# Head transposes and key-norm spreads of a two-block layer kernel: from a stage of their own behind the projection into the projection's jobs

## The chip, the cores and the metric

The kernel runs on one core of a Trainium2 chip. The metric is the device time of one execution in microseconds. One execution was profiled by the hardware; every time in the rows below is from its trace and counts from its first instruction.

## What is computed

A first block (two attention kinds, normed and projected) feeds a second one, which the change touches. There the hidden rows of 512 latent and 256 context tokens are projected once into attention heads and into the streams of an RWKV-7 mixer. All data are float32.

```python
def second_block(x, ...):
    h_lat = modulate(layer_norm(x), sh1, sc1)
    h_ctx = modulate(layer_norm(ctx), mc[0], mc[1])
    mix_l, mix_c = token_mixer(h_lat, h_ctx, w_in, ...)
    ...

def token_mixer(h_lat, h_ctx, w_in, ...):
    q_l, k_l, v_l, rw_l = jnp.split(h_lat @ w_in, ATT_CUTS, axis=-1)
    q_c, k_c, v_c, rw_c = jnp.split(h_ctx @ w_in, ATT_CUTS, axis=-1)
    q_l = apply_axial_rope(head_rms_norm(to_heads(q_l, 8), q_gain), cos, sin)
    k_l = apply_axial_rope(head_rms_norm(to_heads(k_l, 2), k_gain), cos, sin)
    k_c = head_rms_norm(to_heads(k_c, 2), k_gain)
    att_l = gqa_attend(q_l, [k_l, k_c], [v_l, v_c])
    ... rwkv_inputs(token_shift(rw, tshift_mu)) for context and latent, scan, output, @ w_out

def token_shift(p, mu):
    pad = jnp.pad(p, ((0, 0), (1, 1), (0, 0)))
    return p + (0.5 * (pad[:, :-2] + pad[:, 2:]) - p) * mu

def rwkv_inputs(rw, ...):
    r, k, v, wl, al, gl = jnp.split(rw, RWKV_CUTS, axis=-1)
    g = jax.nn.sigmoid(gl) @ gate_up
    kk = to_heads(k * k_k, 8)
    kk = kk / jnp.maximum(jnp.sqrt(jnp.sum(kk * kk, -1, keepdims=True)), L2_EPS)
    wt = jnp.tanh(wl)
    ...
```

Behind the mixer come an output projection, a router and 16 experts.

## The kernel before

The program is one instruction stream for each engine, ordered by semaphores. The stages follow each other: three attention stages (FOX, MLA, GQA) with projections ahead of them, then the RWKV scan, the output projection, the routing and the experts. Between stages stands `phase_end`: an engine drains, counts `phase_left` up and waits until all four have.

**The second projection (PROJ2).** The table `JOBS` gives the order of PE's work: six jobs `gkv` (keys and values of attention, one for each 128 tokens), four `gq` (queries), fourteen `rw` (128 channels each of the RWKV streams, 512 latent columns and, in jobs 4 to 12, 256 context columns) and one `kksum`. A job writes one of four slots of two PSUM banks, slot n mod 4, and names the engine that empties it: "a" is ScalarE, "d" VectorE. PE (`jobs_pe`) waits before job n until job n - 4 is emptied. ScalarE copies an `rw` job to `raw`, POOL adds the two neighbours (L2849), VectorE makes the token shift of it (L2516, L2531, L2532). Behind the shifts of jobs 2 to 7 VectorE norms and rotates one tile of heads (`head_tile`, counted in `qk_roped`), behind those of jobs 4 to 7 it makes `kkT` and its square `kksq`. The job `kksum` (L798) adds the squares over each head's 64 channels: a matmul with the constant `headsum` gives 8 rows of 768 tokens, accumulated over four channel groups j. ScalarE takes the root into `kkn` (8 partitions), VectorE, behind shift 12, the maximum (L2547) and the reciprocal (L2548).

**The stage behind it (QTURN).** After the last job PE waits for all four slots and works off a list of its own. `turn_heads(t)`, for each of six token tiles, transposes the 128 key columns (L1823) and from tile 2 on the four pairs of query heads (L1826). ScalarE copies the keys into `gkD` (L2050) and query heads 0 to 3 into `gqT` (L2054), VectorE query heads 4 to 7 (L2562). `spread_norms(j)` spreads the 8 rows of inverse norms over the 128 channels of group j (L1835, one matmul of 512 and one of 256 columns, held operand of 8 rows), and VectorE multiplies `kkT[:, j]` by it (L2553). ScalarE then takes the sigmoid of `gl` (L2059) and the tanh of `wal` (L2060). Then all engines pass `phase_end`.

**Attention (GQA).** `att_pe` goes through 16 pairs of heads: scores (L590, two halves of 384 keys, one from partitions 0 to 63, one from 64 to 127), transposes of the probabilities (L612), values (L631), and a transpose of the scale (L634). VectorE takes the maxima (L684), ScalarE the exponentials (L653), POOL writes the scales (L708), once it has loaded the constants of the scan (L2853 to L2856, waited for at L2858).

## Time and profile before

| | |
|---|---|
| median of 3 runs | 1527.08 us (1525.13 to 1528.58) |
| the profiled execution, its own time | 1523.7 us |
| its span, first to last instruction | 1521.9 us |
| mean granted clock of TensorE in it | 0.976 of full |
| PE busy / DVE / ACT / POOL | 1419.3 / 759.4 / 411.8 / 207.3 us |
| HBM traffic | 276.63 MB read, 6.29 MB written |

The rows below come from five views. The page sums an execution up. The chain follows the work that ended last back from the end. A timeline lists an engine's instructions in order of time, merged where they are alike, with the idle time before them and what ended it. Windows give each engine's busy time in a stretch and the granted clock of TensorE, where 1.00 is 2.4 GHz and 0.5 is 1.2 GHz; a value between is a mean over both. A float32 matmul leaves two records, so "x8" are four matmuls.

### The profile page before, as it was taken

To read this page: it belongs to the slowest core of one execution; us is meant where nothing else is said; L and a number is where in the kernel's file an instruction comes from. 1 tells how busy PE (TensorE), PEld (TensorE's weight loads), DVE (VectorE), ACT (ScalarE), POOL (GpSimd) and SP (SyncE) were. 2 spreads that over 40 slices of the span, in tenths; PEclk is the share of its full clock that TensorE was granted. 3 is DMA by queue.
4 is the path that set the end of the run, shared out by engine and by line. 5 is a ranking of instruction groups with operands and counts; after the bars stand their busy time and mean duration, and the time that the engine had idled before them with its cause. 6 is when DMAs were issued, how large, how long until landed. Compare 5 with 4: busy or idle time off the path is not lost.

```text
span 1521.9 us, 31900 instructions
## 1 busy us (share of the span) xinstructions
PE 1419.3 (93%) x14011; PEld 820.5 (54%) x14011; DVE 759.4 (50%) x1444; ACT 411.8 (27%) x906; POOL 207.3 (14%) x233
## 2 busy tenths in 40 slices
PE   7999999999999998978899998998999999889897
PEld 4546566764645555757788887565333333223332
DVE  5987546555234827756666776664122232132124
ACT  3220054632110005544455554222100110000102
POOL 1200013100001111023234434021000000000001
PEclk9999999999999998989999999998999999999998
DMA  8576330500411111000000000646999999999994
GB/s 292 177 258 226 134 125 8 177 2 33 172 46 56 56 55 56 1 2 4 4 4 4 4 5 4 248 197 261 428 428 428 426 427 427 428 427 428 427 428 179
DMA packets 51595, 285.00 MB, mean 187 GB/s; under 512 B 4216, under 2 KB 7544, under 8 KB 38016
## 3 DMA queue, kind: packets, MB, share of 16 engines
q1 hardware_dynamic: 48032, 270.41, 44.1%
q0 software_dynamic: 2704, 10.18, 1.9%
q8 instruction: 111, 1.82, 0.5%
q10 hardware_dynamic: 720, 2.36, 0.4%
q14 instruction: 28, 0.23, 0.0%
HBM read 276.63 MB, written 6.29 MB: 186 GB/s over the span
## 4 chain that ended last, share of the span: by engine, by line
PE 70%; DMA 9%; issue 9%; DVE 8%; ACT 3%; POOL 1%; SPq 0%; DVEq 0%; ACTq 0%; POOLq 0%
PE PS L1426 11%; PE PS L766 7%; PE PS L1179 6%; DMA ring<-exp_w_up 5%; PE PS L1472 4%; PE PS L1856 4%; PE PS L1797 4%; PE PS L631 4%; PE PS L612 3%; DMA arena<-exp_w_up 3%; PE PS L596 3%; PE PS L1197 2%; PE PS L1490 2%; PE PS L734 2%; PE PS L728 2%
## 5 line engine op out<-in xcount | busy, mean ns | idle before, releaser
L1426 PE MATMUL PS<-arena 128*64 128x512 f32 x272 | 122.9, 600 | 9.8 <-issue 5.1
L814 PE MATMUL PS<-arena,ring 128*128 128x512 f32 (+1 forms) x368 | 127.6, 508 | 0.0
L1428 PE MATMUL PS<-arena 128*64 128x512 f32 x272 | 123.0, 601 | 0.0
L766 PE MATMUL PS<-ring,arena 128*128 128x512 f32 (+1 forms) x256 | 109.1, 583 | 1.9 <-ACT arena L1949 1.9
L1179 PE MATMUL PS<-arena 64*64 64x64 f32 x3776 | 92.8, 225 | 12.5 <-DVE arena L1558 3.9
L1426 PE MATMUL PS<-ring,arena 128*64 128x512 f32 x208 | 94.3, 602 | 8.8 <-DMA ring<-exp_w_up 6.2
L2240 ACT ACTIVATE arena<-PS 64x512 f32<-64x512 f32 x32 | 18.9, 590 | 305.5 <-PE PS L1428 290.5
L814 PEld LDWEIGHTS PS<-arena,ring 128*128 128x128 f32 x368 | 69.4, 189 | 58.2 <-issue 54.3
L2693 DVE TENSOR_TENSOR arena<-PS,arena 64x512 f32<-64x512 f32 x32 | 22.1, 689 | 152.2 <-PE PS L1474 152.0
L684 DVE TENSOR_REDUCE arena<-PS 128x1 f32<-128x768 f32 (+4 forms) x96 | 62.6, 655 | 65.5 <-PE PS L599 23.4
L2764 DVE TENSOR_TENSOR arena<-arena,PS 64x512 f32<-64x512 f32 x32 | 33.3, 1045 | 122.7 <-ACT arena L2240 122.7
L1428 PE MATMUL PS<-ring,arena 128*64 128x512 f32 x208 | 94.4, 602 | 0.0
L1179 PEld LDWEIGHTS PS<-arena 64*64 64x64 f32 x3776 | 78.2, 136 | 26.6 <-issue 8.5
L2355 DVE SCALAR_TENSOR_TENSOR arena<-ring,arena 128x512 f32<-128x512 f32 x112 | 84.3, 752 | 4.0
L865 ACT ACTIVATE arena<-PS 128x512 f32<-128x512 f32 (+3 forms) x56 | 25.0, 478 | 223.1 <-PE PS L814 112.6
L1426 PEld LDWEIGHTS PS<-arena 128*64 128x64 f32 x272 | 36.1, 138 | 85.2 <-issue 84.6
L766 PEld LDWEIGHTS PS<-ring,arena 128*128 128x128 f32 x256 | 48.6, 193 | 55.6 <-issue 54.9
L653 ACT ACTIVATE arena<-PS,arena 128x768 f32<-128x768 f32 (+4 forms) x96 | 63.5, 662 | 55.5 <-DVE arena L684 53.7
L1474 PE MATMUL PS<-arena 128*64 128x512 f32 x176 | 77.8, 594 | 0.0
L1472 PE MATMUL PS<-arena 128*64 128x512 f32 x176 | 77.8, 594 | 0.0
L1426 PEld LDWEIGHTS PS<-ring,arena 128*64 128x64 f32 x208 | 27.7, 139 | 67.0 <-issue 66.6
L1490 PE MATMUL PS<-arena 128*128 128x512 f32 x112 | 54.0, 618 | 10.5 <-DVE arena L2693 10.5
(406 smaller groups left out, 2720.4 us busy)
## 6 DMA issues: line engine op xcount, KB each, us to landing
arena<-exp_w_down SPq DMA_DIRECT2D x21, 2048.0 KB, 33.3
arena<-exp_w_gate SPq DMA_DIRECT2D x17, 2048.0 KB, 30.9
arena<-exp_w_up SPq DMA_DIRECT2D x17, 2048.0 KB, 35.4
ring<-exp_w_gate SPq DMA_DIRECT2D x13, 2048.0 KB, 35.0
ring<-exp_w_up SPq DMA_DIRECT2D x13, 2048.0 KB, 39.5
ring<-w_ada SPq DMA_DIRECT2D x12, 2048.0 KB, 12.9
ring<-exp_w_down SPq DMA_DIRECT2D x10, 2048.0 KB, 26.5
ring<-w_in SPq DMA_DIRECT2D x9, 2048.0 KB, 7.9
```

The lines of the kernel that those rows point to most:

```text
L631: pe.matmul(bank(7, 0, P, (64 * r, 64 * r + 64)), v, probTs[kind][:, G % 2, r, c * P:c * P + P], start=(c == 0), stop=(c == nk - 1))
L653: act.activation(probs[kind][:, G % 2, r, 0:att_width(kind, qt)], att_scores(kind, qt, r), ACT.Exp, bias=nbias[:, m:m + 1], accum_out=rsum ...
L684: dve.tensor_reduce(nbias[:, m:m + 1], att_scores(kind, qt, r), AX, ALU.max, negate=True)\
L766: mm = pe.matmul(bank(A, 0, n, (0, rows)), xT[:, k, first + i * P:first + i * P + rows], u[:, k, :], start=(k == 0), stop=(k == KT - 1))
L814: mm = pe.matmul(bank(b, 0, n), u[:, k, (i % 4) * P:(i % 4) * P + P], hT[:, k, t0:t0 + n], start=(k == 0), stop=(k == KT - 1))
L1179: mm = pe.matmul(PS[i * 64:i * 64 + 64, lo:lo + 64], lhs(d, j, q), rhs(d, j, q), start=clear == "each" or clear == "bank" and (at, i) not ...
L1426: pe.matmul(bank(c, 0, 512, (0, 64)), x, unit(u)[:, k, c * 512:c * 512 + 512], start=(n == 0 and k == 0), stop=(n == 1 and k == 3))
L1428: mm = pe.matmul(bank(c, 0, 512, (64, 128)), x, unit(u + 1)[:, k, c * 512:c * 512 + 512], start=(n == 0 and k == 0), stop=(n == 1 and k == 3))
L1472: pe.matmul(bank(b, 0, 512, (0, 64)), hidT[:, f, :], rows[:, 0:512], start=(f == 0), stop=(f == 7))
L1474: mm = pe.matmul(bank(b, 0, 512, (64, 128)), hidT[:, f, :], rows[:, 512:1024], start=(f == 0), stop=(f == 7))
L1490: pe.matmul(bank(6 + i % 2), hotT[:, p % 2, t * P:t * P + P], yp[:, n * 512:n * 512 + 512], start=True, stop=True).then_inc(sem("scattered ...
L2355: ins = dve.scalar_tensor_tensor(out=row, in0=u[:, k, :], scalar=csil[:, k, v:v + 1], in1=row, op0=ALU.mult, op1=ALU.add)
```

## The change

The stage QTURN and its barrier go. Its PE work becomes jobs of PROJ2, with slots like the others: `turn` 0 and 1 behind `rw` 4 and 5, `kksum` behind `rw` 9 (it was behind 10), `turn` 2 to 5 behind `kksum` and `rw` 10, 11, 12, and four `kkspread` jobs. ScalarE empties a `turn` alone (eight query heads, four copies); VectorE empties a `kkspread` in one product. `kksum` now writes 104 rows: the two norms of channel group j lie at rows 32 j + 2 j and the one after, each group in a strip of 32 rows. A `kkspread` job holds two matmuls, for groups 0 and 1 or 2 and 3, which read 8 rows each of two different strips and write the slot's two banks: jobs 0 and 1 over 512 columns, 2 and 3 over 256. The shift of `rw` 13 moves into attention's second step on VectorE. ScalarE makes the tanh of `gl` / 2 and of `wal` before pair 3, and POOL turns the first into the sigmoid behind its last scale. PE waits for the last jobs but `rw` 13 and goes on to the scores without a barrier. The squares now lie in `gqT`, whose life begins earlier; every later count of `phase_left` is one lower.

```diff
-                  ("headsum", 32),
+                  ("headsum", 110),
...
-JOBS += [(PROJ2, "rw", _i, "a") for _i in range(11)] + [(PROJ2, "kksum", 0, "a")]
-JOBS += [(PROJ2, "rw", _i, "a") for _i in range(11, 14)]
+for _i in range(14):
+    JOBS.append((PROJ2, "rw", _i, "a"))
+    if _i in (4, 5):
+        JOBS.append((PROJ2, "turn", _i - 4, "a"))
+    if _i == 9:
+        JOBS.append((PROJ2, "kksum", 0, "a"))
+    if 9 <= _i < 13:
+        JOBS.append((PROJ2, "turn", _i - 7, "a"))
+    if 10 <= _i < 13:
+        JOBS.append((PROJ2, "kkspread", _i - 10, "d"))
+    if _i == 12:
+        JOBS.append((PROJ2, "kkspread", 3, "d"))
...
             for i in range(PAIRS + 3):
+                if i == 1 and last_shift:
+                    last_shift(13)
...
-                        mm = pe.matmul(bank(b, 0, n, (0, 8)), C("headsum", j * 8, 8), kk_sq(j)[:, t0:t0 + n],
+                        mm = pe.matmul(bank(b, 0, n, (0, 104)), C("headsum", 6 - 2 * j, 104), kk_sq(j)[:, t0:t0 + n],
                                        start=(j == 0), stop=(j == 3))
+            elif name == "turn":
+                pe.wait_ge(sem("qk_roped"), i + 1)
+                mm = pe.transpose(bank(A, 0, P), gkv[:, i, 0:P], ident)
+                if i >= 2:
+                    for j in range(4):
+                        mm = pe.transpose(bank(B, j * P, P), qn(i - 2)[:, j * P:j * P + P], ident)
+            elif name == "kkspread":
+                pe.wait_ge(*after("kkn_ready"))
+                t0, n = (0, 512) if i < 2 else (512, 256)
+                for q in range(2):
+                    j = 2 * (i % 2) + q
+                    rows = (32 * j, 32 * j + 8)
+                    mm = pe.matmul(bank(A + q, 0, n), C("headspread", j * P, P, rows), kkn[rows[0]:rows[1], t0:t0 + n],
+                                   start=True, stop=True)
...
             jobs_pe(pe, PROJ2, needs_hT)
-            for n in range(len(JOBS) - 4, len(JOBS)):
-                pe.wait_ge(sem("slot_act"), emptied(n)[1])
...
-            for t in range(4):
-                turn_heads(t)
-            for j in range(2):
-                spread_norms(j)
-            for t in range(4, 6):
-                turn_heads(t)
-            for j in range(2, 4):
-                spread_norms(j)
-            phase_end(pe)
+            for n in range(len(JOBS) - 4, len(JOBS) - 1):
+                e, c = emptied(n)
+                pe.wait_ge(sem("slot_dve" if e == "d" else "slot_act"), c)
             att_pe(pe, "gqa")
...
-            act.activation(gl[:, 0:512], gl[:, 0:512], ACT.Sigmoid).then_inc(sem("wal_ready"), 1)
-            act.activation(wal[0:64, :], wal[0:64, :], ACT.Tanh).then_inc(sem("wal_ready"), 1)
-            phase_end(act)
-            att_act(act, "gqa")
+            def low_rank_roots(i):
+
+                if i == 3:
+                    act.wait_ge(sem("shifted"), 14)
+                    act.activation(gl[:, 0:512], gl[:, 0:512], ACT.Tanh, scale=0.5).then_inc(sem("gl_tanh"), 1)
+                    act.activation(wal[0:64, :], wal[0:64, :], ACT.Tanh)
+            att_act(act, "gqa", low_rank_roots)
...
+            def normed_keys(i):
+
+                n = [n for n, job in enumerate(JOBS) if job[1:3] == ("kkspread", i)][0]
+                dve.wait_ge(sem("job_done"), n + 1)
+                t0, width = (0, 512) if i < 2 else (512, 256)
+                keys = kkT[:, 2 * (i % 2):2 * (i % 2) + 2, t0:t0 + width]
+                spread = PS[:, 2 * slot_of(n) * BANK:2 * slot_of(n) * BANK + 2 * BANK].rearrange("p (b n) -> p b n", b=2)[:, :, 0:width]
+                dve.tensor_tensor(keys, keys, spread, ALU.mult).then_inc(sem("slot_dve"), 1)
...
+                if i == 9:
+                    dve.wait_ge(sem("slot_act"), emptied([n for n, j in enumerate(JOBS) if j[1] == "kksum"][0])[1])
+                    link(dve.tensor_scalar(kkn[0:104, :], kkn[0:104, :], L2_EPS, None, ALU.max))
+                    dve.reciprocal(kkn[0:104, :], kkn[0:104, :]).then_inc(stage("kkn_ready"), 1)
+                if 10 <= i < 13:
+                    normed_keys(i - 10)
                 if i == 12:
-                    dve.wait_ge(sem("slot_act"), emptied([n for n, j in enumerate(JOBS) if j[1] == "kksum"][0])[1])
-                    link(dve.tensor_scalar(kkn[0:8, :], kkn[0:8, :], L2_EPS, None, ALU.max))
-                    dve.reciprocal(kkn[0:8, :], kkn[0:8, :]).then_inc(stage("kkn_ready"), 1)
+                    normed_keys(3)
...
             att_pool(pool, "gqa", None)
+            pool.wait_ge(sem("gl_tanh"), 1)
+            pool.tensor_scalar(gl[:, 0:512], gl[:, 0:512], 0.5, 0.5, ALU.mult, ALU.add)
```

On PE, from the last row jobs to the first scores, the order before was this (L814 a row job's matmuls, L1823 and L1826 transposes, L1835 spreads, L590 scores):

```order
L814 MATMUL PS<-arena,ring 128x512 x8
L1823 MATMUL PS<-arena 128x128 x3
L1826 MATMUL PS<-arena 128x128 x4
L1823 MATMUL PS<-arena 128x128
L1826 MATMUL PS<-arena 128x128 x4
L1835 MATMUL PS<-arena 128x512
L1835 MATMUL PS<-arena 128x256
```

Behind these come the other spreads and turns and then the scores. In the changed kernel the same place, from row job 12 on, reads as follows (L842 a row job, L816 and L819 a turn, L826 spreads, L600 scores):

```order
L842 MATMUL PS<-arena,ring 128x512 x8
L842 MATMUL PS<-arena,ring 128x256 x8
L816 MATMUL PS<-arena 128x128
L819 MATMUL PS<-arena 128x128 x4
L826 MATMUL PS<-arena 128x256 x4
L842 MATMUL PS<-arena,ring 128x512 x8
L600 MATMUL PS<-arena 128x384 x8
```

The last turn and the last two spread jobs now stand ahead of row job 13, and the scores stand right behind it.

On VectorE, from the maximum and reciprocal of the norms to attention's maxima, it was this before (L2547 maximum, L2548 reciprocal, L2516 and L2532 the shift, L2562 query heads, L2553 normed keys, L684 attention's maxima):

```order
L2547 TENSOR_SCALAR arena<-arena 8x768
L2548 RECIPROCAL arena<-arena 8x768
L2516 SCALAR_TENSOR_TENSOR arena<-arena 128x512
L2532 SCALAR_TENSOR_TENSOR arena<-arena 128x512
L2562 TENSOR_SCALAR arena<-PS 64x4x128 x4
L2553 TENSOR_TENSOR arena<-arena,PS 128x768 x2
L2562 TENSOR_SCALAR arena<-PS 64x4x128 x4
L2553 TENSOR_TENSOR arena<-arena,PS 128x768 x2
L2570 TENSOR_SCALAR arena<-arena 128x4
L2571 TENSOR_SCALAR arena<-arena 128x4
L684 TENSOR_REDUCE arena<-PS 128x1 x4
```

In the changed kernel, from the shift of row job 12 on (L2523, L2538, L2539 a shift, L2514 normed keys, L698 maxima):

```order
L2523 SCALAR_TENSOR_TENSOR arena<-arena 128x770
L2538 SCALAR_TENSOR_TENSOR arena<-arena 128x256
L2539 SCALAR_TENSOR_TENSOR arena<-arena 128x512
L2514 TENSOR_TENSOR arena<-arena,PS 128x2x256 x2
L2564 TENSOR_SCALAR arena<-arena 128x4
L2565 TENSOR_SCALAR arena<-arena 128x4
L698 TENSOR_REDUCE arena<-PS 128x1 x2
L2523 SCALAR_TENSOR_TENSOR arena<-arena 128x512
L2539 SCALAR_TENSOR_TENSOR arena<-arena 128x512
L698 TENSOR_REDUCE arena<-PS 128x1 x2
```

The maximum and the reciprocal have gone ahead of three row jobs, the copies of query heads are gone from this engine, and the last shift stands between the maxima of the first and of the second pair.

## Rows read from the trace of the kernel before

**Rows 1.** The page, part 1: busy time, share of the span, instructions.

```profile
PE 1419.3 (93%) x14011; PEld 820.5 (54%) x14011; DVE 759.4 (50%) x1444; ACT 411.8 (27%) x906; POOL 207.3 (14%) x233
```

**Rows 2.** The chain that ended last, 566 to 600 us: start, length, what.

```profile
571.66 4.95 DVE arena L2548
...
576.66 3.43 PE PS L1835 x8
...
582.41 5.43 PE PS L1835 x8
...
587.86 0.95 DVE arena L2553
...
588.91 1.67 PE PS L590 x4
...
593.98 1.80 PE PS L590 x8
```

**Rows 3.** Timeline of PE, three stretches: start, length, line, operation, count, idle before.

```profile
272.18 3.70 PE L1775 MATMUL PS<-arena 128*96 128x128 f32 x32
...
540.24 5.33 PE L798 MATMUL PS<-arena 128*8 128x512 f32 x16
545.50 27.77 PE L814 MATMUL PS<-arena,ring 128*128 128x512 f32 x80
...
575.21 0.30 PE L1823 MATMUL PS<-arena 128*128 128x128 f32 x1 [0.63 <-ACT arena L2050]
...
575.79 0.30 PE L1823 MATMUL PS<-arena 128*128 128x128 f32 x1
...
601.90 1.56 PE L590 MATMUL PS<-arena 64*128 64x384 f32 x8
```

**Rows 4.** Windows: busy time of PE, PEld, DVE, ACT, POOL, then PEclk, DMA.

```profile
271.00:275.00 4.00, 4.00 (x38) 3.36 (x35) 3.79 (x9) 2.91 (x7) 0.00 (x0) 1.00 0.30 92
275.00:279.00 4.00, 2.42 (x17) 1.94 (x15) 2.03 (x6) 1.63 (x6) 2.06 (x3) 0.93 1.05 402
279.00:283.00 4.00, 4.00 (x26) 3.55 (x26) 2.18 (x8) 2.71 (x11) 0.80 (x2) 0.65 1.03 385
195.00:199.00 4.00, 2.04 (x11) 1.72 (x10) 1.00 (x4) 2.59 (x7) 0.00 (x0) 0.69 0.98 354
199.00:203.00 4.00, 4.00 (x23) 3.16 (x22) 1.71 (x7) 2.19 (x8) 0.81 (x2) 0.50 1.05 397
572.00:576.00 4.00, 2.48 (x12) 1.17 (x12) 4.00 (x1) 1.72 (x6) 1.04 (x1) 1.00 0.00 0
576.00:580.00 4.00, 3.87 (x13) 1.83 (x11) 3.89 (x6) 3.33 (x8) 0.00 (x0) 0.85 0.00 0
600.00:610.00 10.00, 10.00 (x101) 7.30 (x100) 6.96 (x13) 5.91 (x15) 0.59 (x2) 1.00 0.01 2
```

**Rows 5.** Timeline of DVE (VectorE), 558 to 606 us.

```profile
569.02 0.96 DVE L2516 SCALAR_TENSOR_TENSOR arena<-arena 128x770 f32<-128x770 f32 x1 [8.17 <-POOL arena L2849]
...
570.42 0.75 DVE L2532 SCALAR_TENSOR_TENSOR arena<-arena 128x512 f32<-128x512 f32 x1
...
580.83 1.82 DVE L2553 TENSOR_TENSOR arena<-arena,PS 128x768 f32<-128x768 f32 x2
```

**Rows 6.** Timeline of ACT (ScalarE), 558 to 606 us.

```profile
566.45 0.87 ACT L865 ACTIVATE arena<-PS 128x256 f32<-128x256 f32 x2 [9.45 <-PE PS L814]
...
576.55 1.19 ACT L2054 ACTIVATE arena<-PS 64x512 f32<-64x512 f32 x2
...
586.64 0.83 ACT L2060 ACTIVATE arena<-arena 64x768 f32<-64x768 f32 x1
591.64 1.28 ACT L653 ACT_TABLE_LOAD   x1 [4.17 <-DVE arena L684]
```

**Rows 7.** Timeline of POOL (GpSimd), 558 to 606 us.

```profile
590.36 0.58 POOL L2855 DMA_DIRECT2D arena<-consts  x1
...
598.56 0.39 POOL L2858 TENSOR_SCALAR halves<-arena 128x64 bf16<-128x64 f32 x1 [7.06 <-DMA arena<-consts]
```

More of the change, by code:

```diff
@@ L635, in att_pe, with att_act @@
                     mm.then_inc(sem("pair_done"), 1)
-        def att_act(act, kind):
+        def att_act(act, kind, between=None):
             for i in range(PAIRS + 3):
+                if between:
+                    between(i)
                 if i >= 3:
@@ L929, in job_empty @@
             if name == "kksum":
-                return e.activation(kkn[0:8, :], PS[0:8, A * BANK:A * BANK + TOK2], ACT.Sqrt)
+                return e.activation(kkn[0:104, :], PS[0:104, A * BANK:A * BANK + TOK2], ACT.Sqrt)
+            if name == "turn":
+                half = i // 3 * 64
+                for gg in range(2):
+                    ins = e.activation(gkD[half:half + 64, gg, i % 3 * P:i % 3 * P + P], bank(A, 0, P, (gg * 64, gg * 64 + 64)),
+                                       ACT.Copy)
+                if i >= 2:
+                    for lo in (0, 64):
+                        for gg in range(2):
+                            ins = e.activation(gqT[lo:lo + 64, 4 * gg:4 * gg + 4, (i - 2) * P:(i - 1) * P],
+                                               bank(B, 0, 512, (64 * gg, 64 * gg + 64)).rearrange("p (j t) -> p j t", j=4),
+                                               ACT.Copy, scale=GQA_SCALE)
+                return ins
             if name == "gq":
@@ L1083, in kk_sq @@
         def kk_sq(j):
-            return T("kksq", j * TOK2, TOK2)
+            return T("gqT", j * TOK2, TOK2)
         def rep2(ap, n):
@@ L2043, in _ @@
             jobs_empty(act, "a", PROJ2, last_hT)
-            for t in range(6):
-                act.wait_ge(sem("qk_turned"), t + 1)
-                b = t % 2
-                half = t // 3 * 64
-                for gg in range(2):
-                    ins = act.activation(gkD[half:half + 64, gg, t % 3 * P:t % 3 * P + P],
-                                         bank(b, 0, P, (gg * 64, gg * 64 + 64)), ACT.Copy)
-                if t >= 2:
-                    for lo in (0, 64):
-                        ins = act.activation(gqT[lo:lo + 64, 0:4, (t - 2) * P:(t - 1) * P],
-                                             bank(2 + b, 0, 512, (0, 64)).rearrange("p (j t) -> p j t", j=4),
-                                             ACT.Copy, scale=GQA_SCALE)
-                ins.then_inc(sem("qkT_ready"), 1)
-            act.wait_ge(sem("shifted"), 14)
-            act.activation(gl[:, 0:512], gl[:, 0:512], ACT.Sigmoid).then_inc(sem("wal_ready"), 1)
-            act.activation(wal[0:64, :], wal[0:64, :], ACT.Tanh).then_inc(sem("wal_ready"), 1)
-            phase_end(act)
-            att_act(act, "gqa")
+            def low_rank_roots(i):
[4 more added lines that the diff above has]
+            att_act(act, "gqa", low_rank_roots)
             phase_end(act)
@@ L2507, in head_tile, with shifted_rows @@
                 dve.wait_ge(sem("qk_roped"), t + 1)
-            for i in range(14):
+            def normed_keys(i):
[5 more added lines that the diff above has]
+                dve.tensor_tensor(keys, keys, spread, ALU.mult).then_inc(sem("slot_dve"), 1)
+            def shifted_rows(i):
                 latent_only = i < 4 or i == 13
@@ L2533, in _ @@
                     .then_inc(sem("shifted"), 1)
+            for i in range(13):
+                shifted_rows(i)
                 if i == 1:
```

60 lines of the change are left out of this document (10 added, 50 removed).

## The prediction, made before the change was run

> **What bounds the kernel now.** I read the page first, then the chain of work that ended last over the stage that the change touches, then the granted clock there, then each engine in order of time. The page says that PE is busy for 93% of the span [rows 1], so a gain has to come from a place where PE waits or runs slowly. The chain shows such a place right behind the second projection. It runs through VectorE's reciprocal of the key norms (4.95 us), then through PE's spreads and transposes, the last normalised keys (0.95) and the barrier into the first scores [rows 2]. The projection's last matmul ends at 545.50 + 27.77 = 573.27 [rows 3] and the first scores start at 588.91 [rows 2]. Those 15.6 us hold work for PE of about half that length at full speed. The rest is idle time and a low clock: of 572 to 576 PE is busy for 2.48 of 4 us, and in the next 4 us the mean granted clock falls to 0.85 [rows 4]. From there on it is at 0.5, that is 1.2 GHz. The eight spreads cost the same number of streamed columns in two halves, yet the first half takes 3.43 us and the second 5.43 [rows 2].
>
> **The price of the moved PE work.** The six turns hold 22 transposes. A turn of five starts 0.58 us before the next one (575.21 and 575.79, [rows 3]), so four turns of five and two turns of one cost 4 x 0.58 + 2 x 0.12 = 2.6 us. The spreads stream 4 x (512 + 256) = 3072 columns. The sum of squares streams 3072 as well and took 5.33 us at full clock [rows 3], so spreads that run one behind the other cost 5.3. But now the two spreads of a job read rows 0 to 8 and 32 to 40 (or 64 to 72 and 96 to 104) and write two banks. The nearest row for such pairs is that of attention's scores, whose two halves read partitions 0 to 63 and 64 to 127: four matmuls of 384 columns, 1536 in all, took 1.56 us (601.90, [rows 3]), where the price above gives 2.67. That is a factor of 0.58. I take it, since it is the only row with two row groups side by side: 5.33 x 0.58 = 3.1 us, with 5.3 as the other end.
>
> The Trainium skill, "TensorE: Matmul & The Clock Gate", Part 3, says the same of small matmuls in different strips of 32 rows, and measured 3.07 times for four at once. If all four strips of the last two jobs overlapped fully, an estimate from that page would take another half microsecond off.
>
> **Where attention starts.** The turns and spreads now stand between projection jobs, so the last projection matmul ends at 573.27 + 2.6 + 3.1 = 579.0, and the first scores stand right behind it with no barrier. Against 588.91 that is **9.9 us** earlier. I take 0.3 back for ten more job changes on PE. This holds only if nothing else is late, so each cover is worked out here:
> - VectorE. Row job 12 ends on PE 6.9 us ahead of the projection's end, at 566.3 (the last three row jobs stream 16,384 columns in 27.77 us, and the last of them 4096). VectorE ended its shift at 570.42 + 0.75 = 571.2 [rows 5], 4.9 later. Now it has no reciprocal behind it but two products of 512 columns; products of 768 took 0.91 each [rows 5], so at most 1.8. That makes 6.7 at most. PE, behind the same job, has a turn (0.58), the last two spread jobs (1.0) and row job 13 (6.9), so 8.5. The cover is 1.8 us. If it is gone, each microsecond more is a microsecond later.
> - ScalarE empties row job 12 in 0.87 and turn 5 with four copies of about 0.6 and two smaller ones [rows 6], under 4.5 us in all against the same 8.5. The copies of the second four heads, now ScalarE's, are hidden here.
> - The inverse norms. The sum of squares now runs one row job earlier. Behind it come the root over 768 columns (about 0.9, as the copies of 768 [rows 6]), the maximum (0.5) and the reciprocal (4.95 [rows 2]), 6.4 in all. The root and the reciprocal go over 104 partitions where it was 8, which adds no column. PE has a turn, row job 10 (10.4) and a turn before the first spread needs them, 11.5. Cover 5 us.
> - Row job 13's shift, now behind attention's first two maxima, is at most the 2.2 us of a full shift [rows 5]. VectorE waits about 2.7 us for the second pair of scores at that place (below), so it is hidden.
> - POOL issues its four loads behind its last neighbour sum. The constants needed 8.2 us from issue (590.36) to the first instruction that waited for them (598.56) [rows 7]. Now the third load is issued at about 579.0 + 2.6 (a copy and a neighbour sum, from 566.45 [rows 6] to 569.02 [rows 5]) + 1.2 (two issues of 0.6 [rows 7]) = 582.8, and POOL's first scale is there 8.2 + 0.7 later, at 591.7. PE's need for it, just before 601.9 [rows 3] in the kernel before, moves up by 9.6 and the 0.8 below, to 591.3, and less with a fall of the clock. Uncovered that is 0.4 us at most, and I cost it at nothing.
> - The two tanh instructions stand before pair 3 on ScalarE, 0.83 for the larger [rows 6], 1.5 together. Between 600 and 610 ScalarE is busy for 5.91 of 10 [rows 4], so 1.9 us are free in a pair's 4.7. The 78 more columns of constants and POOL's last step on the gate come far from any wait, and I cost them at nothing. A table for exp is still loaded at the first pair (1.28 [rows 6]); the load that goes is that of the sigmoid, which was done before the barrier opened.
>
> **The first pair.** Its first scores ran at half clock, 1.67 us on the chain [rows 2], where at full clock its two matmuls are half of the 1.56 of four. That gives about **0.8 us** more.
>
> **The clock at the start of attention.** This term is the uncertain one. From the first scores to the second scores there were 593.98 - 588.91 = 5.07 us [rows 2]; now 4.2, of which PE works 1.56 and stands for 2.7. In the two earlier attention stages the clock fell behind such a gap: at the second one PE was busy for 2.42 of 4 us, and the clock was then below full for (1 - 0.93) x 8 + (1 - 0.65) x 8 = 3.4 us at half; at the first it was busy for 2.04 of 4, and at half for 6.5 us or more [rows 4]. The kernel before was spared this, because its fall came earlier and had passed by 593. Half clock for 3.4 us costs PE 1.7 us of work, for 6.5 it costs 3.3, and no fall costs nothing. I take **1.7 us** lost, since a single gap with the work then dense behind it is nearer to the second attention stage.
>
> **Sum.** -9.9 + 0.3 - 0.8 + 1.7 = -8.7 us. The profiled execution took 1523.7 us, so it gives 1515.0. The median of the three runs shown is 1527.1, 3.4 above it, and the forecast for the median is 1527.1 - 8.7 = **1518.4 us**. Later stages follow through the same barriers and start as much earlier. About 3 us (0.2%) is what a measurement of this kernel can tell from no change.
>
> **Rivals.**
> - *The spreads do not pair, or the clock stays down longer at the start of attention.* Unpaired spreads cost 2.2 us more, a fall as at the first attention 1.6 more. Either gives 1520.0 to 1520.6, both 1522.2. For it speaks that the rows of 8 partitions have no parallel run in this trace. Against it, the pairs of 64. Chance 0.21.
> - *A wait takes the barrier's place, and there is hardly a gain.* The place is the last product of the keys on VectorE, which attention's scores wait for in the same banks. It decides once VectorE is later than its 1.8 us of cover, and has eaten the gain (down to 3 us) once it is 7.5 us later than worked out. VectorE had no such delay in the same jobs before. The time would be about 1526. Chance 0.07.
> - *The spreads pull the clock down inside the projection, and it gets slower.* The spreads stream 8 rows, and in the kernel before the clock stayed at half through all of the second half of them, though PE had no gap there [rows 2]. If each of the three places with spreads brought on a fall as long as at the first attention, 3.3 us of work each, the loss would be 9.9, and with 3.3 at attention's own start the sum is -9.9 + 0.3 - 0.8 + 9.9 + 3.3 = +2.8, so 1529.9, and unpaired spreads make it 1532. It decides where the falls together cost more than 10.4 us. Against it: each place now lasts about 1.0 us of spreads between jobs of 7 to 10 us at full rate, and the transposes beside it hold the clock. In the stage before the second attention, 32 transposes ran for 3.70 us on end [rows 3] while the clock was at 1.00 from 271 to 275 [rows 4]. Chance 0.05.
>
> The Trainium skill has a rule against the change here, on the same page ("TensorE: Matmul & The Clock Gate", Part 4): the full clock does not engage for transposes. By that rule the three places would each be low for 1.6 us, not 1.0, and the slower rival (1529.9) would deserve perhaps three times its chance. The 3.70 us of transposes at full clock disagree, so I leave the chance where the rows put it.
>
> **How the numbers follow.** The forecast with its spread (clock term 0 to 3.3, spreads 2.7 to 3.5) has 0.67 and runs from 1516 to 1521. The first rival reaches to 1522.2. Runs of the kernel before differ by 3.4 us, so I widen by 2 at either end: 1514.0 to 1524.2, which leaves out the last two rivals and a little of the rest. Faster by over 3 us: 0.67 + 0.20 = 0.87. Within 3 us: 0.07 and 0.01 from the first rival, 0.08. Slower: 0.05.
>
> **What would show it.** Right: the first attention scores start within half a microsecond of the projection's last matmul, near 579; the paired spreads of 512 columns take about 1 us a job; PE has no idle time between the projection's jobs, and its clock is 1.00 up to the scores; then there is a gap of under 3 us and a dip of the clock for 3 to 4 us. Wrong: PE waits for VectorE before the first scores or before the first spread, a spread job of two times 512 columns takes 1.7 us, or the granted clock falls between 530 and 579. A gain under 5 us with attention starting at 579 would mean that the lost time lies in the clock behind it.

## The result, and the profile after

The changed kernel took a median of 1513.94 us (8 runs, 1511.18 to 1518.56), the kernel before, on the same chip, 1525.62 (8 runs, 1522.18 to 1529.23). The ratio is 0.9929 with a 95% interval of 0.9913 to 0.9945: 10.8 us less by the ratio, 11.7 by the medians. The profiled execution took 1513.3 us with a span of 1511.5 (before: 1523.7 and 1521.9), at a mean granted clock of 0.982 (0.976). The forecast was 1518.4, the range 1514.0 to 1524.2: the sign is right, and the time lies 0.06 us under the low end of the range. The forecast started from a median before of 1527.1; with the ratio applied to that, the time would be 1516.2, inside the range.

The page, part 1, against [rows 1]:

```profile
PE 1409.9 (93%) x14011; PEld 816.4 (54%) x14011; DVE 755.2 (50%) x1436; ACT 413.9 (27%) x913; POOL 208.2 (14%) x234
```

PE is busy for 9.4 us less, almost the whole gain of the span (10.4): the same number of instructions, 14011, done in less time. Timeline of PE, the last jobs of the projection and the start of attention (L842 row jobs, L816 and L819 turns, L826 spreads, L600 scores, L644 transpose of the scale):

```profile
547.08 0.27 PE L816 MATMUL PS<-arena 128*128 128x128 f32 x1
547.19 0.60 PE L819 MATMUL PS<-arena 128*128 128x128 f32 x4
547.72 1.13 PE L826 MATMUL PS<-arena 8*128 8x512 f32 x4
548.78 10.59 PE L842 MATMUL PS<-arena,ring 128*128 128x512 f32 x32
...
571.96 0.71 PE L826 MATMUL PS<-arena 8*128 8x256 f32 x8
572.60 7.13 PE L842 MATMUL PS<-arena,ring 128*128 128x512 f32 x16
579.67 1.56 PE L600 MATMUL PS<-arena 64*128 64x384 f32 x8
583.15 1.80 PE L600 MATMUL PS<-arena 64*128 64x384 f32 x8 [1.92 <-ACT arena L665]
...
592.06 0.33 PE L644 MATMUL PS<-arena 128*128 128x128 f32 x1 [1.19 <-POOL arena L722]
```

Nothing stands between the jobs, and the first scores follow the last row job without idle time (in these rows a start may lie a little ahead of the end before it: 547.19 against 547.08 + 0.27; so prices are taken from start to start). They start at 579.67, where [rows 2] had 588.91. A spread job takes 1.06 us (547.72 to the next job's start at 548.78), and the last two jobs together 0.64 (571.96 to 572.60). Windows, with the columns of [rows 4]:

```profile
548.00:580.00 32.00, 32.00 (x108) 17.10 (x108) 9.93 (x15) 10.85 (x24) 4.41 (x3) 1.00 0.18 66
580.00:584.00 4.00, 2.08 (x12) 0.69 (x8) 3.17 (x4) 3.53 (x6) 3.32 (x5) 1.00 0.31 85
584.00:588.00 4.00, 4.00 (x27) 2.32 (x26) 3.81 (x6) 2.36 (x5) 0.00 (x0) 1.00 1.01 332
```

PE works for all of 32.00 us at a clock of 1.00. Then comes one gap (2.08 of 4 us busy), and the clock does not fall behind it: in [rows 4] it was 0.85, as the mean of 576 to 580. What follows is in the other engines. VectorE:

```profile
537.85 4.95 DVE L2558 RECIPROCAL arena<-arena 104x768 f32<-104x768 f32 x1
...
576.16 1.28 DVE L2514 TENSOR_TENSOR arena<-arena,PS 128x512 f32<-128x512 f32 x2
...
580.63 1.82 DVE L698 TENSOR_REDUCE arena<-PS 128x1 f32<-128x768 f32 x2 [3.04 <-PE PS L600]
582.37 0.68 DVE L2523 SCALAR_TENSOR_TENSOR arena<-arena 128x512 f32<-128x512 f32 x1
583.09 0.75 DVE L2539 SCALAR_TENSOR_TENSOR arena<-arena 128x512 f32<-128x512 f32 x1
584.11 1.84 DVE L698 TENSOR_REDUCE arena<-PS 128x1 f32<-128x768 f32 x2 [0.27 <-PE PS L600]
```

The reciprocal ends at 542.80, 4.9 us ahead of the first spread; the last key products at 577.44, 2.2 us ahead of the scores; the shift of row job 13 lies between the maxima of two pairs, and VectorE waits another 0.27 us behind it for the second scores. ScalarE at attention's first pair:

```profile
579.77 0.60 ACT L893 ACTIVATE arena<-PS 128x512 f32<-128x512 f32 x1 [4.30 <-PE PS L842]
580.81 1.28 ACT L665 ACT_TABLE_LOAD   x1 [0.43 <-ACT arena L893]
582.10 0.90 ACT L665 ACTIVATE arena<-PS,arena 128x768 f32<-128x768 f32 x1
```

The table load stands ahead of the exponential as in [rows 6], but now it runs *beside* the first maximum (580.63) and no longer behind it. POOL:

```profile
582.68 0.59 POOL L2848 DMA_DIRECT2D arena<-consts  x1
...
591.26 0.39 POOL L2851 TENSOR_SCALAR halves<-arena 128x64 bf16<-128x64 f32 x1 [7.45 <-DMA arena<-consts]
591.71 0.52 POOL L722 COPY arena<-arena 128x128 f32<-128x128 f32 x2
```

The first instruction that waits for the constants starts 8.6 us after their issue, and PE's first scale transpose (592.06) waits 1.19 us for POOL: a wait that [rows 7] did not have on PE's path.

**Where the gain lies.** This table is worked out from the timelines of every kernel profiled in this study. All times after the first column count from the first matmul of the projection (L834 here, L806 before), because that start scatters by 5 us between executions in work that no edit touches. The last column is from the first scale transpose to PE's last matmul, work that the edits hardly touch. Each row is one execution.

| kernel | start of the projection | first scores | second scores | first scale | from there to PE's end |
|---|---|---|---|---|---|
| before | 390.09 | 198.82 | 203.89 | 211.55 | 909.77 |
| the change | 391.09 | 188.58 | 192.06 | 200.97 | 908.60 |
| again | 393.72 | 188.59 | 192.07 | 201.30 | 908.33 |
| unpaired | 394.31 | 191.81 | 195.30 | 204.54 | 911.37 |
| barrier | 390.12 | 190.64 | 194.97 | 204.18 | 907.19 |
| turns_last | 393.63 | 200.35 | 204.08 | 212.26 | 911.12 |
| scales_first | 391.06 | 188.57 | 192.05 | 199.70 | 905.39 |
| scales_warm | 394.85 | 188.58 | 191.58 | 199.34 | 904.93 |
| fill | 392.12 | 188.57 | 192.05 | 200.36 | 906.09 |
| all_three | 391.63 | 188.57 | 191.98 | 199.63 | 909.70 |
| shift_before | 389.42 | 188.58 | 194.12 | 203.35 | 907.42 |
| spreads_last | 389.58 | 190.22 | 193.94 | 203.78 | 908.20 |

The stage itself gained 10.58 us: 10.24 up to the first scores, 1.59 more up to the second, and 1.25 given back up to the first scale. Its own parts repeat to 0.02 us between executions of equal code (188.57 to 188.59), while the columns at either end scatter by 5 to 6.5 us. So effects of 1 to 3 us are read from the trace here, and the medians only say which side.

### The profile page after: what moved, and what is told of

Same layout as the page of the kernel before. It is cut to its first block, busy times and chain, and to the rows that moved or that the text cites. A ratio compares the mean times of both kernels' runs of the same rounds, so it can differ in the third digit from the quotient of the medians.

```text
span 1511.5 us, 31899 instructions
## 1 busy us (share of the span) xinstructions
PE 1409.9 (93%) x14011; PEld 816.4 (54%) x14011; DVE 755.2 (50%) x1436; ACT 413.9 (27%) x913; POOL 208.2 (14%) x234
## 4 chain that ended last, share of the span: by engine, by line
PE 75%; DVE 10%; DMA 9%; ACT 3%; issue 2%; POOL 0%; SPq 0%; DVEq 0%; ACTq 0%; POOLq 0%
PE PS L1466 11%; PE PS L842 8%; PE PS L1219 7%; DMA ring<-exp_w_up 5%; PE PS L780 5%; PE PS L1512 5%; PE PS L1864 4%; PE PS L1837 4%; PE PS L641 3%; PE PS L622 3%; DMA arena<-exp_w_up 3%; PE PS L606 3%; PE PS L1237 2%; DVE arena L2352 2%; PE PS L1530 2%
## 5 line engine op out<-in xcount | busy, mean ns | idle before, releaser
L842 PE MATMUL PS<-arena,ring 128*128 128x512 f32 (+1 forms) x368 | 128.6, 510 | 0.0
L1466 PE MATMUL PS<-ring,arena 128*64 128x512 f32 x208 | 96.0, 611 | 9.4 <-DMA ring<-exp_w_up 5.9
L842 PEld LDWEIGHTS PS<-arena,ring 128*128 128x128 f32 x368 | 69.4, 190 | 59.0 <-issue 54.3
L1468 PE MATMUL PS<-ring,arena 128*64 128x512 f32 x208 | 96.1, 611 | 0.0
L698 DVE TENSOR_REDUCE arena<-PS 128x1 f32<-128x768 f32 (+4 forms) x96 | 62.5, 655 | 63.1 <-PE PS L600 22.9
```

The lines of the kernel that those rows point to most:

```text
L698: dve.tensor_reduce(nbias[:, m:m + 1], att_scores(kind, qt, r), AX, ALU.max, negate=True)\
L842: mm = pe.matmul(bank(b, 0, n), u[:, k, (i % 4) * P:(i % 4) * P + P], hT[:, k, t0:t0 + n], start=(k == 0), stop=(k == KT - 1))
L1466: pe.matmul(bank(c, 0, 512, (0, 64)), x, unit(u)[:, k, c * 512:c * 512 + 512], start=(n == 0 and k == 0), stop=(n == 1 and k == 3))
L1468: mm = pe.matmul(bank(c, 0, 512, (64, 128)), x, unit(u + 1)[:, k, c * 512:c * 512 + 512], start=(n == 0 and k == 0), stop=(n == 1 and k == 3))
```

## The experiments

Theory A: the gain comes from running turns and spreads between projection jobs, where other engines have cover and the clock holds; the barrier is a small part. Theory B: the barrier was the cost. Open beside it were the pairing, the clock at attention's start, the wait for POOL and the table load. Each ratio is against runs of the kernel before on the same chip, whose medians were 1528.21 (for again to turns_last), 1527.34 (scales_first to all_three) and 1528.67 (the last two).

### again: the change unaltered

> The changed kernel once more, for a second trace and as the yardstick of the others. My theory (A): the gain is the serial stage between projection and scores, 15.6 us before, whose PE work now lies between projection jobs; so the first scores start within 0.2 us of the projection's last matmul in this trace too, and the time is 11 to 12 us under the kernel before. Rival (C), the clock: in the first trace no fall of the clock stood behind the first scores, though I had counted 1.7 us of loss for one. If that was luck, this trace may show a stretch of 3 to 7 us at half clock between 580 and 592, and a time 2 to 3 us above the first; if PE's standing there is too short for a fall, the clock is 1.00 from 570 to 655 again.

Measured: 1514.36 us, ratio 0.9915 (0.9891 to 0.9939). PE, where the first trace had no fall of the clock:

```profile
582.31 1.56 PE L600 MATMUL PS<-arena 64*128 64x384 f32 x8
585.79 2.26 PE L600 MATMUL PS<-arena 64*128 64x384 f32 x8 [1.92 <-ACT arena L665]
587.98 2.69 PE L622 MATMUL PS<-arena 128*128 128x128 f32 x12
590.60 1.56 PE L600 MATMUL PS<-arena 64*128 64x384 f32 x8
...
595.02 0.33 PE L644 MATMUL PS<-arena 128*128 128x128 f32 x1
```

The same wait of 1.92 us stands ahead of the second scores, and this time the clock is at half for 3.4 us: the granted clock is 0.87 over 584 to 588 and 0.70 over 588 to 592, and (0.13 + 0.30) x 8 = 3.4. The second scores and two blocks behind them take 2.26 + 2.69 + 1.56 = 6.51 us, in the first trace 1.80 + 1.53 + 1.61 = 4.94: a fall costs 1.57. But the first scale no longer waits for POOL, so it comes 9.23 us behind the second scores instead of 8.91. The fall costs 0.3 net, since in the first trace a wait of PE stood where its cost falls here.

### unpaired: eight rows instead of four row groups

```diff
-                  ("headsum", 110),
+                  ("headsum", 32),
...
-                    rows = (32 * j, 32 * j + 8)
+                    rows = (0, 8)
```

Both matmuls of a job read the same 8 rows, as in the kernel before; the constants, the root, the maximum and the reciprocal go back to 8 rows with them.

> The norms summed into 8 neighbouring rows again, so that both matmuls of a spread job read the same rows 0 to 8. In the trace of the changed kernel the four spread jobs took 1.06 + 1.06 + 0.64 us. If two spreads run at a time only because they read different strips of rows, the jobs take 1.7 + 1.7 + 1.7 = 5.1 us here, the first scores start 2.3 us later, and the time is 2.3 us above the changed kernel. If the spreads are cheap because of the full clock alone, nothing changes. The rows in the root, the maximum and the reciprocal (8 for 104) should change no duration.

Measured: 1519.89 us, ratio 0.9954 (0.9935 to 0.9973). Spreads on PE, a job of 512 columns each and the last two jobs:

```profile
551.19 1.98 PE L826 MATMUL PS<-arena 8*128 8x512 f32 x4
553.10 10.59 PE L842 MATMUL PS<-arena,ring 128*128 128x512 f32 x32
...
577.14 1.99 PE L826 MATMUL PS<-arena 8*128 8x256 f32 x8
```

To the next job it is 1.91 us a place (551.19 to 553.10), where paired spreads took 1.06, 1.06 and 0.64. In sum 5.74 against 2.76, and the first scores come 3.23 us later; 0.26 of that lies ahead of the first spread (turn 3 starts 156.25 us behind the projection's start, in the change 155.99). So the four row groups are worth 3 us of the 10.6. The medians say 5.5 (against the run "again"), with intervals that overlap by a little: 3 is in the trace, the rest is within the scatter of the columns at either end.

### barrier: `phase_end` put back

```diff
+            phase_end(pe)
             att_pe(pe, "gqa")
```

The same line for ScalarE, VectorE and, ahead of its four loads, POOL; later counts of `phase_left` go up by one.

> The changed kernel with the barrier put back ahead of attention, all jobs staying where they are. Theory A: the barrier alone is cheap. It opens when POOL has made the last neighbour sum, 1.8 us behind the projection's last matmul, so the scores start about 2 us later; ScalarE's table load goes behind the first maximum again, 0.8 more; PE's wait of 1.2 us for POOL's first scale goes. Sum +1.6 (1 to 3). Theory B: the barrier and the drains were what cost; then most of the gain, 6 us or more, is lost here. The clock: PE stands longer ahead of the second scores here, 2 us at the barrier and 3 behind the first scores; a fall of the clock there would add 2 to 3 us.

Measured: 1516.69 us, ratio 0.9937 (0.9915 to 0.996). PE, then ScalarE:

```profile
580.76 1.56 PE L600 MATMUL PS<-arena 64*128 64x384 f32 x8 [2.00 <-POOLq L416]
585.09 2.53 PE L600 MATMUL PS<-arena 64*128 64x384 f32 x8 [2.77 <-ACT arena L665]
```

```profile
582.75 1.28 ACT L665 ACT_TABLE_LOAD   x1 [3.36 <-DVE arena L698]
```

The barrier costs 2.00 us ahead of the first scores, where it waits for POOL to finish the last neighbour sum. Another 0.85 follows at the second scores (4.33 behind the first, not 3.48), because the table load stands behind the maximum again, as in [rows 6]. At the first scale it is 3.2 us against the first trace and 2.9 against "again", which had a fall of the clock like this one. The stage keeps 7.4 of its 10.6 us with the barrier in place: theory B explains some 3 us.

### turns_last: all turns behind row job 13, no barrier

```diff
-    if _i in (4, 5):
-        JOBS.append((PROJ2, "turn", _i - 4, "a"))
...
-    if 9 <= _i < 13:
-        JOBS.append((PROJ2, "turn", _i - 7, "a"))
...
+JOBS += [(PROJ2, "turn", _i, "a") for _i in range(6)]
```

PE now waits for all of the last four jobs, which are turns, ahead of the scores.

> No barrier, but the six turns as the last jobs of the projection, behind row job 13; the spreads stay between the row jobs. Theory A: what pays is that the turns lie between other jobs. At the end ScalarE's copies are bare: 2 x 0.55 + 4 x 2.95 = 12.9 us behind the last row job, of which the scores wait for all but the first pieces, so the scores start 11 to 12 us behind row job 13's end less the 2.6 us of turns that are no longer in front: 9 to 10 us later than in the changed kernel, about as late as in the kernel before. Theory B (the barrier was the cost): within 3 us of the changed kernel.

Measured: 1528.86 us, ratio 0.9999 (0.9982 to 1.0016). PE, then a window of it:

```profile
581.97 0.60 PE L816 MATMUL PS<-arena 128*128 128x128 f32 x4
593.98 2.93 PE L597 MATMUL PS<-arena 64*128 64x384 f32 x8 [11.41 <-ACT arena L964]
```

```profile
584.00:594.00 10.00, 0.02 (x2) 0.05 (x2) 0.00 (x0) 9.72 (x21) 0.39 (x1) 0.64 0.53 180
```

The last turn is done at 582.6, and the scores wait 11.41 us for ScalarE's copies; from 584 to 594 ScalarE is busy for 9.72 of 10 us and the clock is down to 0.64. The whole gain is gone at the first scores (200.35, before 198.82), with no barrier there and the spreads still paired. One thing is not kept equal to the kernel before: all copies are ScalarE's here, where VectorE had the second four heads, so 11.41 is more than the old tail would have cost. The run shows that the copies need cover; it doesn't price the old tail.

### scales_first: POOL's wait for the scan's constants behind attention's scales

```diff
+            att_pool(pool, "gqa", None)
             pool.wait_ge(sem("lora_loaded"), 48)
             pool.tensor_scalar(outweigh_half, ...)
-            att_pool(pool, "gqa", None)
```

> POOL writes attention's scales first and waits for the scan's constants only behind them. In the first trace of the changed kernel PE stood 1.2 us for POOL's first scale, which came behind the constants' landing; in the second trace, where the clock fell to half for 3.4 us at the same place, it did not stand. Theory: the two hide each other, both end at about the same time, so a run with no fall gains 1.2 us here and a run with a fall gains about nothing; in the trace PE has no wait for POOL in the first pairs. Rival: nothing changes, because the wait is behind ScalarE's or VectorE's work of the first pairs anyway.

Measured: 1509.94 us, ratio 0.9897 (0.9869 to 0.9926). PE:

```profile
583.11 1.80 PE L600 MATMUL PS<-arena 64*128 64x384 f32 x8 [1.92 <-ACT arena L665]
...
590.76 0.33 PE L644 MATMUL PS<-arena 128*128 128x128 f32 x1
```

The wait of 1.19 is gone and nothing took its place: the first scale comes 1.27 us earlier. The clock did not fall (granted 1.00 from 580 to 600), behind the same 1.92 us of idle time as in the run "again", where it did. The expectation had a second half, that an execution with a fall gains nothing here; no trace of this kernel shows one, so it stays open. The price is that of one execution, too: from the issue of the constants to the first instruction that waits for them it was 8.0 us in fill, 8.6 in the change and 9.1 in barrier, and PE's wait in fill was 0.59.

### scales_warm: also a one-column exponential behind the last turn

```diff
+                if (name, i) == ("turn", 5):
+                    act.activation(warm, ident[:, 0:1], ACT.Exp)
```

> As the run with the scales first, and an exponential of one column behind turn 5's copies, so that the table for exp is loaded while the last row job still runs. The load ended 0.5 us behind the first maximum in the changed kernel. So the first exponential should start 0.5 us earlier, the second scores 3.0 us behind the first instead of 3.5, and the time falls by 0.5 against the run with the scales first. If PE's stand there gets short enough, the clock stays up: 1.5 us more in such runs.

Measured: 1512.03 us, ratio 0.9898 (0.987 to 0.9926). ScalarE, then PE:

```profile
579.25 1.28 ACT L2047 ACT_TABLE_LOAD   x1
```

```profile
586.43 1.80 PE L601 MATMUL PS<-arena 64*128 64x384 f32 x8 [1.44 <-ACT arena L666]
```

The table is loaded during row job 13, and the second scores come 3.00 us behind the first instead of 3.48. That makes another 0.36 us at the first scale.

### fill: two matmuls of 512 columns behind the first scores

```diff
+                    if kind == "gqa" and i == 0:
+                        for _ in range(2):
+                            pe.matmul(bank(5), C("ident"), C("headspread"), start=True, stop=True)
```

They write a bank that nothing reads: work that the computation does not need.

> The changed kernel with two matmuls of 512 columns into a bank that nobody reads, behind the first scores, where PE stands for 1.9 us. They take 1.7 us and end ahead of the second scores. If the fall of the clock at 587 in the second trace comes from PE standing there, this trace has no fall between 580 and 600, and the second scores come no later. If the fall comes from something else (the loads of the scan's constants at that time, or the run), it stays in some traces. Time: 0 to 1.5 us under the changed kernel.

Measured: 1513.79 us, ratio 0.9925 (0.9899 to 0.995). PE:

```profile
582.18 1.98 PE L613 MATMUL PS<-arena 128*128 128x512 f32 x4
584.17 1.80 PE L600 MATMUL PS<-arena 64*128 64x384 f32 x8
...
592.48 0.33 PE L647 MATMUL PS<-arena 128*128 128x128 f32 x1 [0.59 <-POOL arena L725]
```

The gap is full (1.98 us from 582.18, where 1.7 was expected), the second scores keep their place, and the clock does not fall. But it did not fall in the change and in scales_first either, where the gap is open, so this trace can't show that the filling kept it up. Whatever it kept would be worth 0.3 us beside POOL's wait.

### all_three: the three together

> Scales first, table early and the filling matmuls together. No wait for POOL, no fall of the clock, and the first exponential 0.5 us earlier: the first scale's transpose 8.9 us less 1.2 less 0.4 behind the second scores' start in the first trace, that is about 7.5 us. The filling matmuls may now end 0.2 us behind the exponential. Against the changed kernel 1.5 to 2 us less, so about 13 us under the kernel before.

Measured: 1512.56 us, ratio 0.991 (0.9886 to 0.9933). PE waits for nothing at the start of attention, and the first scale is at 199.63, no better than scales_first alone (199.70): the second scores come at 191.98, right behind the matmuls that fill the gap, which so take 0.40 of the 0.48 us that the earlier table had freed in scales_warm (191.58).

### shift_before: row job 13's shift ahead of attention's maxima

```diff
-            for i in range(13):
+            for i in range(14):
                 shifted_rows(i)
...
-            att_dve(dve, "gqa", mixT2, shifted_rows)
+            att_dve(dve, "gqa", mixT2)
```

> Row job 13's token shift back ahead of attention's first maximum on VectorE. In the changed kernel POOL ends the neighbour sum 1.8 us behind the projection's last matmul, the shift takes 1.4 us, and the first maximum starts 0.96 us behind the first scores' start. If the shift is worth its move, the first maximum starts at 3.3 us behind the scores' start instead of 0.96, the second scores come 1.8 us later (the table load covers 0.5 of the 2.3), and the wait for POOL's first scale (1.2 us in a trace without a fall of the clock) goes: +0.6 to +1.8 in all. If VectorE has time anyway, nothing.

Measured: 1517.29 us, ratio 0.9934 (0.9918 to 0.9951). VectorE, then ScalarE:

```profile
579.98 0.69 DVE L2523 SCALAR_TENSOR_TENSOR arena<-arena 128x512 f32<-128x512 f32 x1 [4.21 <-POOL arena L2843]
580.70 0.75 DVE L2539 SCALAR_TENSOR_TENSOR arena<-arena 128x512 f32<-128x512 f32 x1
...
581.51 1.82 DVE L698 TENSOR_REDUCE arena<-PS 128x1 f32<-128x768 f32 x2
```

```profile
579.14 1.28 ACT L665 ACT_TABLE_LOAD   x1 [0.44 <-ACT arena L893]
582.50 0.90 ACT L665 ACTIVATE arena<-PS,arena 128x768 f32<-128x768 f32 x1 [2.08 <-DVE arena L698]
```

The shift needs POOL's sum, which needs ScalarE's copy of the last row job, so it ends at 581.4 and the first maximum starts 3.51 us behind the scores' start (578.00) instead of 0.96. Half a microsecond comes back, since the table is already loaded when the maximum is there. The second scores are 2.06 late, more than expected, and the first scale 2.05 behind the run "again", which had a fall of the clock of the same length (3.4 us).

### spreads_last: the four spread jobs behind row job 13

```diff
-    if 10 <= _i < 13:
-        JOBS.append((PROJ2, "kkspread", _i - 10, "d"))
-    if _i == 12:
-        JOBS.append((PROJ2, "kkspread", 3, "d"))
+JOBS += [(PROJ2, "kkspread", _i, "d") for _i in range(4)]
```

VectorE's key products stand in one row behind them, ahead of attention, and PE waits for all four.

> The four spread jobs as the last jobs, behind row job 13; the turns stay between the row jobs. No PE work is added. Theory A: what stands behind the last row job is bare: the spreads 2.8 us on PE, and VectorE's products 1.2 + 1.2 + 0.65 + 0.65 behind them, of which the scores wait for all. The row job ends 2.8 us earlier, the scores start about 1.1 + 3.7 = 4.8 us behind it, so 2.0 us later than in the changed kernel, and PE stands for 2 us there, with a fall of the clock possible (1.5 us). So +2 to +3.5, a quarter of what the turns cost at the same place. Rival: the spreads are as dear there as the turns, 8 us or more, because of the clock alone.

Measured: 1517.09 us, ratio 0.9931 (0.9918 to 0.9944). PE, then the chain of waits:

```profile
574.82 1.57 PE L823 MATMUL PS<-arena 8*128 8x512 f32 x16
579.80 2.93 PE L597 MATMUL PS<-arena 64*128 64x384 f32 x8 [3.41 <-DVE arena L2511]
```

```profile
574.88 1.08 PE PS L823 x8
...
575.99 3.56 DVE arena L2511 x4
```

All eight spreads take 1.57 us on end, less than the 2.76 of the change: the four matmuls of 512 columns, one for each row group, take 1.08 together. But VectorE's products (3.55) now have no cover, PE stands for 3.41 us, and the clock falls at 578.4 for 10.2 us, so the first scores take 2.93. The first scale is 2.8 us later than in the change (2.5 than in "again"). The ratios don't show it (0.9931 against 0.9929), with intervals of 0.0013 and 0.0016 to either side, 2 us or more. In the profiled executions, too, most of it is hidden: the projection happened to start 1.5 us earlier here, and the last column of the table is 0.4 shorter.

## Why the prediction was right, and where its terms were off

**The mechanism held.** The forecast put the gain into the 15.6 us behind the projection and said that attention would start with its last matmul. It does, with no wait, at a clock of 1.00. turns_last, which takes the cover away, loses all of it; barrier loses some 3 us of 10.6. The rows before say what the 15.6 us were made of (PE, then windows):

```profile
574.17 0.41 PE L1823 MATMUL PS<-arena 128*128 128x128 f32 x2 [0.89 <-ACT arena L865]
...
588.91 2.93 PE L590 MATMUL PS<-arena 64*128 64x384 f32 x8 [1.09 <-DVEq L406]
```

```profile
580.00:584.00 4.00, 4.00 (x13) 2.82 (x13) 3.91 (x6) 2.56 (x7) 0.00 (x0) 0.50 0.00 0
584.00:588.00 4.00, 3.82 (x7) 1.66 (x5) 2.57 (x5) 3.42 (x5) 0.00 (x0) 0.50 0.00 0
```

PE stood for 0.89 + 0.63 (575.21, [rows 3]) + 1.09 = 2.6 us. It worked at half clock for about 1.2 us of 576 to 580 (0.85) and for 4.00 + 3.82 behind that, which costs half of 9.0, so 4.5. The pairing is worth 3.0 by the run unpaired. Together that is 10.1 of the 10.24 by which the first scores moved: the steady clock is the largest part, then the pairing, then the waits, of which the one at the barrier, behind VectorE's last product, is 1.09. That the clock fell before because PE stood is likely from the order (0.89 and 0.63 us of idle time, then the fall), but no run tests it alone.

**Start of attention: -9.9 + 0.3 forecast, -10.24 measured** against the projection's start (-9.24 on the clock of the span, as the projection happened to start 1.0 later). The 0.3 for ten job changes did not show, and the spreads took 2.76 instead of 3.1. The forecast took the factor of two strips of 64 rows (0.58) for all jobs. At two groups a job it is 1.06 against 5.33 / 3 = 1.78, that is 0.60; in the last two jobs four groups ran at once, 0.64 for the same columns, or 2.8 times as fast as one after the other, and 3.4 times in spreads_last (5.33 / 1.57). The Trainium skill ("TensorE: Matmul & The Clock Gate", Part 3) gives 3.07 for four strips of 32 rows with 512 columns. The two figures here lie on either side of that, with 8 rows in use in each strip, and of the half microsecond that the prediction named beside it 0.42 came (3 x 1.06 against 2.76).

**The covers.** VectorE's was forecast at 1.8 us and is 2.2, the inverse norms' 5 and is 4.9; ScalarE ends turn 5 at 575.5, 4.2 ahead of the end of row job 13. Rival 2 (a wait of VectorE's last product takes the barrier's place) needed a delay that did not come. spreads_last shows what it would have been: 3.41 us of idle time and a fall of the clock.

**First pair: -0.8 forecast, -1.59 measured.** The full clock gave its share: the first maximum starts 0.96 us behind the first scores instead of 1.70, so 0.74. The other 0.85 the prediction excluded, in its words "a table for exp is still loaded at the first pair". It is, but in the compiled program of the change the load waits for the copies and the exponential for the maximum, where before the load itself waited for the maximum. With the barrier put back the load is behind the maximum again and the 0.85 are lost. All runs without the barrier have the load ahead of the maximum's end, the two kernels with it (before, barrier) behind; why the compiled program differs so was not tried by itself.

**The clock at the start of attention: +1.7 forecast, 0 measured.** This is the term that was furthest off. Its size was right (1.57 in "again"), but it was charged as certain, and as if nothing stood behind it. The change and scales_first show no fall behind the same 1.92 us, again and unpaired do; and where it falls, POOL's wait hides all but 0.3.

**POOL's first scale: nothing forecast, 1.19 measured.** The prediction worked out an uncovered 0.4 and put it at nothing. Counted from the first scores, POOL was there about when it was forecast: the constants were issued some 0.5 us sooner (3.0 us behind the scores' start, where 582.8 less 579.3 is 3.5), and the wait for them was 0.4 longer (8.6, not 8.2). PE was there 0.8 us sooner than forecast, as the first pair was, and 0.4 + 0.8 is the 1.19. scales_first takes the wait away and gains 1.27, so the price is shown for an execution without a fall of the clock.

**How the errors add up.** The start of attention came out 0.64 better than forecast, the first pair 0.79 and the clock 1.7; POOL's wait took 1.25 back. So the stage's -10.58 against -8.7 is a miss of 1.9 that would have been 3.1 without the wait that was left out: that the sum is as near as it is, is in part luck.

**The slower rival** (spreads pull the clock down inside the projection) did not come: the clock is 1.00 from 548 to 588. The Trainium skill (the same page, Part 4) states that the full clock does not engage for transposes. Turns of five transposes (0.6 us) lost no clock here; since they stand between dense matmuls, this is no test of transposes alone. The first rival's price for unpaired spreads, 2.2, was too low: 3.0 by the run's spreads, because two matmuls in a row of the same rows took 1.91 and not 1.78 (0.4 in sum) and the paired ones 0.34 less than forecast.

**What is left over.** The terms of the stage come to -10.58 in the one trace and -10.25 in the other. The spans differ by 10.4, and the medians by 11.7 in one comparison and 13.9 in the next (1514.36 against 1528.21). The rest lies in other stages, where the clock falls at other places and for other lengths from one execution to the next; it was not traced further and may be scatter.

**Beyond both kernels:** scales_first (0.9897) and scales_warm (0.9898) have the lowest medians of all, about 16 us under the kernel before by these ratios. That they are faster than the change as well is shown by the trace (1.3 and 1.6 us at the first scale); the intervals of the times overlap with the change's and with each other's.

## What to carry to other kernels

Put the small matmuls that other engines must finish between large jobs of the same engine, one job early enough for the copy behind them. Here the steady clock gave 4.5 us, the waits that went 2.6, the one at the barrier among them. Where small matmuls follow each other, let them read different strips of rows: that gave 3.0. Before costing a moved start, look at every transfer that is issued ahead of it on the queue of an engine that the new start needs; a wait placed ahead of unrelated work becomes the next bound. Do not sum a likely fall of the clock with a wait behind it: the later of the two decides.

## What the runs showed that was not expected

- Four row groups of 8 rows side by side take 1.57 us where the same columns took 5.33 in the sum of squares (3.4 times) and 5.74 in unpaired spreads (3.7 times), and they run side by side across two jobs, too (0.64); two matmuls of the same rows cost more than their columns (1.91 for 1024 columns, where a chain of accumulating ones took 5.33 for 3072).
- An idle time of 1.92 us at one and the same place is followed by a fall of the clock in some executions (again, unpaired) and by none in others (the change, scales_first). A single trace doesn't tell whether a gap costs a fall.
- A table load's place moves with the waits that the compiled program gives it: with a barrier ahead of attention it stood behind the first maximum, without one beside it, and that was worth 0.85 us.
